# Wider beat plan for the recurrent side programs of tiles 1 and 2, with 2.8 beats to a column

## What was changed

More beats are planned for each piece of `Others`, and a column gives 2.8 beats in place of 2.667. Recomputed from the constants:

| beat (columns of tile 0 before it) | before | after |
|---|---|---|
| projection of the last blocks, beats each | 6 | 9 |
| heads begin, `HEADS_AT` | 69 (25.9) | 100 (35.7) |
| beats for a head of tile 2 / of tile 1 | 3 / 2 | 4 / 3 |
| heads end, `END` | 109 (40.9) | 156 (55.7) |
| from `END` to the out projection | 6 | 22 |
| queries begin, `ROUTE` | 149 (55.9) | 212 (75.7) |
| beats for a block of queries | 9 | 12 |
| cached blocks begin | 191 (71.6) | 266 (95.0) |
| prompt's attention begins | 457 (171.4) | 532 (190.0) |
| beats of all 576 columns | 1536 | 1612 |

Everything behind the cached blocks stands 75 beats later and keeps its own length. `SHARES` is moved along, and two of its early entries are changed. On VectorE the join of a head now stands in the same beat as its update.

```diff
 def first_beat(slot):
-    return 8 * slot // 3
+    return 14 * slot // 5
@@ class Others
-    HEADS_AT = 69
-    PER = (3, 2)
-    END = HEADS_AT + 8 * 3 + 8 * 2
-    OUT = END + 6
+    N_SPAN = 9
+    HEADS_AT = N_AT + 8 * N_SPAN + 10
+    DEC_SPAN, T_SPAN = 4, 3
+    END = HEADS_AT + MH * (DEC_SPAN + T_SPAN)
+    OUT = END + 22
@@ start_of, head_at
-        return q if q < 2 else 2 + 2 * (q - 2) if q < 10 else self.N_AT + 6 * (q - 10)
+        return q if q < 2 else 2 + 2 * (q - 2) if q < 10 else self.N_AT + self.N_SPAN * (q - 10)
-        return self.HEADS_AT + (3 * u if u < MH else 3 * MH + 2 * (u - MH))
+        return self.HEADS_AT + (self.DEC_SPAN * u if u < MH else self.DEC_SPAN * MH + self.T_SPAN * (u - MH))
@@ route_pe
-                yield from at(self.ROUTE + 9 * j + 2 * c)
+                yield from at(self.ROUTE + 12 * j + 3 * c)
-        yield from at(self.ROUTE + 37)
+        yield from at(self.ROUTE + 49)
@@ act: store
-                if beat == self.start_of(q) + (1 if q < 2 else 2 if q < 10 else 7):
+                if beat == self.start_of(q) + (1 if q < 2 else 2 if q < 10 else self.N_SPAN + 1):
@@ act: queries
-            yield from at(self.ROUTE + 9 * j + 8)
+            yield from at(self.ROUTE + 12 * j + 11)
-            yield from at(self.ROUTE + 9 * j + 12)
+            yield from at(self.ROUTE + 12 * j + 16)
-        yield from at(self.ROUTE + 38)
+        yield from at(self.ROUTE + 50)
@@ dve
             for u in range(2 * MH):
-                if beat == self.head_at(u) + 1:
+                if beat == self.head_at(u) + 2:
                     self.update(dve, step, u)
-            for u in range(2 * MH):
-                if beat == self.head_at(u) + 2:
                     self.join(dve, step, u)
@@ the top-16 passes of the late tiles, the cached blocks
-        return 1 if r == 1 else self.others.ROUTE + 23 + 39 * (r - 2)
+        return 1 if r == 1 else self.others.ROUTE + 30 + 39 * (r - 2)
-        self.cached = CachedBlocks(st, S, self.first, [more[:, 0], more[:, 1]], self.others.ROUTE + 42)
+        self.cached = CachedBlocks(st, S, self.first, [more[:, 0], more[:, 1]], self.others.ROUTE + 54)
-SHARES = ((0, (3,)), (40, (1, 2, 3)), (66, (3,)), (115, (1, 2, 3)), (172, (3,)), (290, (1, 3)), (445, (3,)), (538, (1, 3)),
-          (628, ()), (728, (1, 3)), (919, ()), (983, (3,)), (1097, (1, 2, 3)), (1301, ()), (1385, (1, 3)))
+SHARES = ((0, (3,)), (40, (1, 2, 3)), (94, (3,)), (178, (1, 3)), (243, (3,)), (360, (1, 3)), (520, (3,)), (613, (1, 3)),
+          (703, ()), (803, (1, 3)), (994, ()), (1058, (3,)), (1172, (1, 2, 3)), (1376, ()), (1460, (1, 3)))
```

More of the change, by code:

```diff
@@ L2790, in pe @@
         for q, (kind, i) in enumerate(self.outs()):
-            span = 1 if q < 2 else 2 if q < 10 else 6
+            span = 1 if q < 2 else 2 if q < 10 else self.N_SPAN
             for c in range(DC):
```

## The program it belongs to

```python
def chunk_step(carry, xs):                       # mLSTM
    ...
    s = jnp.einsum('bthd,bshd->btsh', qc, kc) * w_d
    num = w_a[..., None] * jnp.einsum('bthd,bhde->bthe', qc, c_prev) + jnp.einsum('btsh,bshe->bthe', s, vc)
    ...
    c_new = decay[..., None, None] * c_prev + jnp.einsum('bsh,bshd,bshe->bhde', w_last, kc, vc)
    ...
y = (o_gate * hid).astype(h.dtype) @ w_out

def one_block(x):                                # PEER
    q = (x @ w_q).reshape(blk, P_HEADS, P_QDIM)
    ...
    u = u_tab[expert]
    v = v_tab[expert]
    act = jax.nn.gelu(jnp.einsum('nd,nhkd->nhk', x, u).astype(jnp.float32), approximate=False)
    return jnp.einsum('nhk,nhkd->nd', (gate * act).astype(v.dtype), v)

for layer in range(DEPTH):
    ...                                          # norm, mixer, residual, norm
    xp = xp + peer_ffn(rmsnorm(xp, norm_ffn[layer]), ...)
```

## Where the time went without the edit

| | |
|---|---|
| median of 3 runs | 2472.39 us (2471.04 to 2484.48) |
| the profiled execution's own time | 2473.92 us |
| its span in the profile | 2472.0 us |
| PE busy (weight loads) | 1928.1 us, 78% (963.0) |
| DVE busy | 1473.1 us, 60% |
| ACT busy | 756.9 us, 31% |
| POOL busy | 1453.8 us, 59% |
| DMA moved | 832.65 MB, mean 337 GB/s |
| the two gathers, L3519 and L3535 | 576 issues each, POOL busy 695.5 and 664.7 us |
| PE L3663 | 782.4 us busy |

### One profiled run, no edit

The page is one execution under the profiler, slowest core; times in us unless marked ns, Lnnn a source line. Parts: engine busy times, 40 slices in busy tenths (PEclk is TensorE's granted clock), DMA queues, the critical chain, the costliest instruction groups (busy, mean ns, idle before and its releaser), DMA issues. The chain is left out here.

```text
span 2472.0 us, 22911 instructions
## 1 busy us (share of the span) xinstructions
PE 1928.1 (78%) x7072; PEld 963.0 (39%) x7072; DVE 1473.1 (60%) x3473; ACT 756.9 (31%) x1772; POOL 1453.8 (59%) x1234
## 2 busy tenths in 40 slices
PE   7779675879988876898778888777768777749666
PEld 5474242364444433565512455452223333313211
DVE  2358366469745454466783366586376787754753
ACT  1222112118876650342221243122132333302111
POOL 0025424367888885667476464747476676557774
PEclk9889856999999988989889888888888998969879
DMA  8769748899989999989899976998899999899897
GB/s 301 300 221 371 212 136 241 300 376 386 399 332 382 382 374 400 387 304 394 334 403 379 350 280 225 391 341 295 303 412 385 368 383 414 303 381 363 313 368 284
DMA packets 276273, 832.65 MB, mean 337 GB/s; under 512 B 47220, under 2 KB 56184, under 8 KB 266808
## 3 DMA queue, kind: packets, MB, share of 16 engines
q0 software_dynamic: 175456, 671.18, 72.1%
q1 hardware_dynamic: 100416, 151.68, 17.5%
q10 hardware_dynamic: 280, 8.32, 0.8%
HBM read 825.37 MB, written 14.04 MB: 340 GB/s over the span
## 5 line engine op out<-in xcount | busy, mean ns | idle before, releaser
L3519 POOL DMA_INDIRECT f_u<-in_peer_u_dram,f_idx x576 | 695.5, 1207 | 490.2 <-DVE g_dot L3606 261.8
L3663 PE MATMUL g_acc<-g_vrow,g_diag 128*128 128x512 f32 (+1 forms) x1472 | 782.4, 667 | 197.0 <-DMA g_vrow<-in_peer_v_dram,f_idx 101.5
L3535 POOL DMA_INDIRECT g_vrow<-in_peer_v_dram,f_idx x576 | 664.7, 1154 | 400.8 <-PE g_acc L3663 161.4
L3606 DVE CUSTOM_DVE_ANT_0 f_u<-f_u,f_h 128x1024 f32<-128x1024 f32 x576 | 691.7, 1220 | 144.2 <-DMA f_u<-in_peer_u_dram,f_idx 124.8
L3663 PEld LDWEIGHTS g_acc<-g_vrow,g_diag 128*128 128x128 f32 (+1 forms) x1472 | 266.5, 195 | 628.2 <-issue 487.5
L3579 DVE SCALAR_TENSOR_TENSOR x<-g_vrow,g_w,x 128x1024 f32<-128x1024 f32 x208 | 266.5, 1281 | 79.4 <-DMA g_vrow<-in_peer_v_dram,f_idx 67.7
L3629 ACT ACTIVATE g_diag<-const,g_w 128x128 f32<-128x128 f32 (+1 forms) x368 | 128.8, 380 | 190.5 <-DVE g_w L3562 185.5
L601 PE MATMUL g_side<-g_slab 128*128 128x512 f32 (+3 forms) x288 | 126.3, 580 | 55.9 <-DMA g_slab<-in_nsa_w_in_dram 54.7
L461 PE MATMUL g_side<-g_slab 128*128 128x512 f32 x256 | 132.8, 601 | 4.3 <-ACT g_slab L499 2.5
L3636 ACT ACTIVATE g_gelu<-g_dot 128x4 f32<-128x4 f32 x144 | 29.3, 204 | 310.2 <-DVE g_dot L3606 300.1
L499 ACT ACTIVATE g_slab<-g_more 64x256 f32<-64x256 f32 x256 | 97.0, 379 | 52.7 <-PE g_more L450 49.5
(11 more groups left out here) (527 smaller groups left out, 2420.4 us busy)
## 6 DMA issues: line engine op xcount, KB each, us to landing
g_slab<-in_peer_w_q_dram SPq DMA_DIRECT2D x18, 2048.0 KB, 19.6
g_slab<-in_nsa_w_in_dram SPq DMA_DIRECT2D x15, 2048.0 KB, 19.1
g_slab<-in_mlstm_w_in_dram SPq DMA_DIRECT2D x12, 2048.0 KB, 13.7
g_slab<-in_nsa_w_out_dram SPq DMA_DIRECT2D x6, 2048.0 KB, 16.5
f_u<-in_peer_u_dram,f_idx POOLq DMA_INDIRECT x576, 8.6
g_vrow<-in_peer_v_dram,f_idx POOLq DMA_INDIRECT x576, 8.3
g_slab<-in_state_win_kv_dram SPq DMA_DIRECT2D x8, 1024.0 KB, 8.8
out_win_s_dram<-in_state_win_kv_dram ACTq DMA_DIRECT2D x1, 8128.0 KB
```

The lines of the kernel that those rows point to most:

```text
L3519: pool.indirect_dma_start(u[:, i % RU, :], None, u_table, bass.IndirectOffsetOnAxis(ap=idx[:, col:col + 1], axis=0), element_offset=layer ...
L3535: pool.indirect_dma_start(vrow[:, i % RV, :], None, v_table, bass.IndirectOffsetOnAxis(ap=idx[:, col:col + 1], axis=0), element_offset=lay ...
L3606: dve.tensor_tensor_reduce(row, row, h[:, t, :], 1.0, 0.0, ALU.mult, ALU.add, dot[:, g % 2, k:k + 1]).then_inc(dotted, 1)
L3663: mm = pe.matmul(acc[0:n, a, :], diag[:, q % (2 * GRP), 0:n], vrow[:, i % RV, a * 512:a * 512 + 512], start=first and on_pe[i] == on_pe[GR ...
```

## A guess before measuring

The prediction took gathers to bound most of the kernel, and the side program from 300 to 480 us. 50 us given back later minus 20 us early cost made 30 us gained: 2442 us, range 2408 to 2476 us.

## On the chip

Run time went up by 0.67%.

The kernel after took 2490.69 us (median of 4 runs, 2488.05 to 2494.29) against 2471.72 us of the kernel before (4 runs, 2468.68 to 2484.48) in the same comparison: ratio 1.0067, 95% interval 1.0034 to 1.0100. A second, longer comparison (last experiment but one) gave 2490.2 against 2483.56 us, ratio 1.0015, interval 0.9993 to 1.0037. The median of the kernel after repeats within a microsecond; the kernel before moves by over 1% from run to run (2464 to 2498 us in the fast runs of all comparisons; ratios use fast runs alone), and its later medians are 2483.6 to 2488.5 us. So the change is no gain: somewhere between nothing and 0.7% slower, where 1.2% faster was forecast. The trace of the kernel before is of an execution some 12 us shorter than these (2472.0 us in the profile), so differences between single traces can be larger than those between medians.

A forecast was written before the change was run, and what follows sets the result against it.

The forecast's parts named there:

- Step 1: From 300 to 480 us the side program bounds the kernel: only 27 columns pass in 180 us, at 123 to 296 GB/s.
- Step 2: State and out weights get about 4 and 6 more columns of lead; TensorE had waited 15.9 and 25.3 us.
- Step 3: Ahead of the cached blocks, 23 more columns: 11 to 12 fill idle DMA, others cost 31 us, less some 10: 20.
- Step 4: Later side programs, DMA busy 0.94, lose 23 columns: about 62 us back at most, 50 if partly bound by own chains.
- The strongest way to the other side: Head chains lengthen, later programs, bound by own waits, give back only 20 us: about 2490 us; slower had chance 0.10.

The follow-up runs named there:

- last experiment but one: The kernel after, unchanged, run once more against the kernel before: 2490.2 us against 2483.56 us, ratio 1.0015.

## Review

### Why the prediction was wrong

Forecast were 2442 us, 30 us less than before, because 23 columns moved from the late side programs into an idle stretch should cost 20 us there and give back 50 us later. Measured were 2490.7 us, 19 us more in the first comparison, and 2490.2 us, 7 us more, in the second.

**The main cause.** The wide plan lets the gathers run where they had stood still, and two small loads beside them, for which the side program waits, became slower. The mLSTM state of tile 2 (2 MB, 8192 pieces of 512 B and 4 B) took 51.6 us to issue in place of 41.9, and TensorE's wait for it grew from 15.9 to 27.4 us. The weights of the cached blocks' compressor came late too: w1 (1 MB in pieces of 256 B) took, with the small w2, 30.4 us to issue in place of 4.4, and TensorE's wait for them, at the door of the cached blocks, grew from 10.1 to 29.9 us. Together these waits grew by 31.3 us, the size of the forecast gain. With w1 alone loaded in rows of 2 KB (its values then stand in other places than the arithmetic needs) the wide kernel took 2470.8 us (0.9927 of the kernel before), and with the state in large rows too 2439.0 us (0.9808), bytes and number of DMAs unchanged. So the two loads in small pieces cost the wide kernel 19 and 32 us. How much of it the change brought is less sure. The kernel before with w1 in rows took 2475.0 us (0.9958), so it gained 0.4% where the wide kernel gained 0.9%; its own wait fell by 1.7 us only, against 17.5 us in the wide kernel. The second step, 32 us, takes away all 27.4 us of the state's wait and some 5 us that were not traced further; it was not run on the kernel before, whose own wait for the state was 15.9 us. So the 2439 us, near the forecast 2442, do not bear it out: part of them are waits that the kernel before has as well.

That fuller queues beside them slow the pieces is read from the traces. GpSimd issued 23 gathers of columns while the state was issued, 17 before. At the door it issued twelve, and four of the cached blocks' own rows, where before it had just paused; with everything from the cached blocks on put 12 beats later, the weights met nine and none of the cache's rows and took 15.9 us to issue, and the kernel 2481.9 us. Holding the gathers back with all else as it is was not tried, nor were the moved update on VectorE and the changed entries of `SHARES` tried alone.

**Step 1: the side program, not the gathers, bounds the kernel from 300 to 480 us.** Right. With 15 columns more ahead of their end, the heads end 30.2 us later, and the stretch from there to the queries takes 84.3 us in place of 83.9 with five more columns in it (the prediction counted six). DMA rose there from 279 to 358 GB/s.

**Step 2: more columns of lead shorten the waits for the state and the out weights.** Right for the out weights (25.3 to 13.1 us). Wrong for the state, whose wait grew by 11.5 us: this is the step that failed. A lead in columns helps only if the columns and the load take as long as before. Five columns started between the first issue of the state and TensorE's arrival in place of one, but in 26.1 us in place of 27.9; and the load took 9.7 us longer beside them. The sign was there: the kernel before already took 41.9 us to issue these 16 DMAs, and TensorE waited for the last of them.

**Step 3: the 23 early columns cost about 20 us net.** Mis-sized. They cost 39.7 us by the start of the cached blocks (51.7 us in a second trace of the same kernel): 16.3 us for ten ahead of the heads, 13.9 us for five among the heads (with the longer state wait in it), nearly nothing for five behind them, 9.1 us for the rest. The sum had no term for the stretch behind: there the first 48 beats of the cached blocks took 94.5 us in place of 67.3, another 27.2 us, of which the door wait grew by 19.8. Its old size, 10.1 us, stood in the trace of before, but the forecast took rows of 240 to 480 us only for its waits. An estimate from the two traces: without the growth of the two waits, 31.3 us, the cost up to there is 36 us in place of 67, and with the 48 us of step 4 given back the change would have gained some 12 us, still under half of the forecast 30.

**Step 4: the later programs give back 50 us.** The sum came out near by luck, at 48 us (the kernel after is 66.9 us late 48 beats into the cached blocks and 18.9 us at the last column), and not for the reason given. Over half of it, 27.5 us, came back in the rest of the cached blocks, with only four to five columns fewer in them, and in the kernel with w1 in rows, which has no long stall ahead of it, 27.1 us came back there too; why was not followed up. From the prompt's attention on, 18.6 columns fewer gave back 20.5 us, 1.1 us each and not 2.2; in a second trace of the same kernel it was 33.1 us, 1.8 us each. With 2.8 beats from the cached blocks on as the only change to the kernel before, it took 2517.0 us (ratio 1.0118): each of 21.6 columns gave back 1.6 us and cost 3.2 us behind the side work. So 2.8 beats there are by themselves a loss of 1.2%.

**The strongest way to the other side** was put as about 2490 us, with the later programs giving back only 20 us and the heads slowed. The time came out there, in part by luck: behind the cached blocks the give-back was small (20.5 us, 33.1 in the second trace), but the slow loads were in neither case.

The Trainium skill, DMA: Bandwidth & Descriptors, section "Queues, rings and completion order", states that each DMA engine goes round between the queue rows that have work, a packet at a time. By that rule a load of thousands of small pieces on SyncE's row would take its turns between packets of the gathers' row, and its time would follow the number of its pieces and the fullness of the other row. The runs agree: w1 and w2 took 30.4 us to issue under dense gathers and 4.4 us in the kernel before, and with w1 in rows of 2 KB in the wide kernel 4.3 us. They don't show the turns themselves.

### What to carry to other kernels

Before an idle stretch is filled, list the loads that run in it and count their pieces: here such a load took 51.6 us in place of 41.9 with more gathers beside it, and a lead that the plan made four columns longer was 1.8 us shorter in time. Measure lead in microseconds, in the plan as it will run. When work is moved from a late stretch to an early one, price both ends by runs: here a column gave back 1.1 to 1.8 us where the side program has chains of its own, and cost 3.2 us behind it. Look at the door of each stage that follows too: here TensorE waited 29.9 us for one load, ScalarE and VectorE stood behind it, and GpSimd issued nothing for 21.7 us.

### What the runs showed of the hardware

- The duration of a DMA issue on SyncE is not fixed: the same two DMAs of 256 KB in pieces of 256 B took 1.22 us to issue in the kernel before and 16.39 us in the kernel after, and 1.78 us there when the pieces were of 2 KB. In that stretch a long issue was the sign of a load that came late.
- 8192 pieces of 512 B and 4 B, 2 MB in all, took 41.9 to 51.6 us to issue; the same bytes in 512 rows of 4 KB and 512 pieces of 32 B took 10.1 us, with the gathers running.
- Kernels that differ little can scatter differently: the kernel before gave 2464 to 2498 us in 53 of 54 runs, the kernel after 2481 to 2494 us in 16 runs.
